# Three row buffers, squares kept apart, two bank pairs for the turned rows and another queue for g_attn in the first projection chunk of an encoder step

## The chip, the cores and the metric

The kernel runs on one core of one Trainium2 chip. The metric is the device time of one execution in microseconds (us), the median of three runs. The profile comes from one further execution. Engines: PE is TensorE (PEld its weight loads), DVE is VectorE, ACT is ScalarE, POOL is GpSimd, SP is SyncE, which only issues DMAs here.

## The reference

One layer of a hybrid encoder over 1024 prompt rows and 32 sample rows, 1024 wide, float32:

```
xn = rms_norm(x, g_attn)                                  # row by row, 1024 wide
q, k, v, qi, ki, wi, u, vs = split(xn @ w_in)             # 512,512,512,512,64,8,512,512
q, k, qi, ki = rope(...)
scores = sum_h wi_h * relu(qi_h . ki) * scale             # indexer, chunk-causal
attn = softmax attention over the top 256 keys of each query, 8 heads x 64
sgu  = gelu(u) * (W_s layer_norm(gelu(vs)) + b_s)         # 128-position chunks, W_s masked
h = x + concat(attn, sgu) @ w_out
y = rms_norm(h + (silu(hn @ w_gate) * (hn @ w_up)) @ w_down, g_final),  hn = rms_norm(h, g_ffn)
```

The sample rows attend also to a cache of 1024 earlier keys and values. Outputs are y, the new k, v, ki, and the normalised vs rows of the sample. The change touches only the first line and what stands beside it.

## The kernel before

Nothing is scheduled by a planner: each of the five engines has its own program, written out by hand, and runs it in order; semaphores join them. Everything lives in one SBUF tensor M, cut by hand into regions that later stages use again.

The 1056 rows are nine tiles of 128 (NT = 9; the last holds the 32 sample rows four times). The projection runs in seven column chunks, in the order qi, ki, vs, u, k, v, q (c = 0 to 6), and each chunk over the nine tiles. Float32 accuracy is had from float16: every operand is a high part plus the rest, and each product takes three matmuls. So a 512-wide step of `main` (L901) is 24 matmuls.

Chunk 0 (qi) also makes the normalised and turned rows xnT that all the chunks read. For each tile t:

- SP `load_x` loads 128x1024 float32 into `xs` (two buffers). It waits until `x_norm` has read tile t - 2.
- ACT `x_square` (L1263) sums the squares; what it writes elementwise goes into `xn32`, the same buffer that `x_norm` fills later, so it waits until PE has turned tile t - 2.
- POOL `x_rms` (L683, L685) makes (sum + eps) ** -0.5 with two tiny instructions.
- DVE `x_norm` (L1730) multiplies row, factor and g_attn (`gA`), into `xn32` (two buffers).
- PE `X` (L898) turns it with eight float32 transposes into PSUM banks 0 and 1. There is one such pair, so X(t) waits for `x_low` of tile t - 1.
- ACT `x_cast` (L1267) makes the high half of xnT from the bank pair, DVE `x_low` (L1735) the low half.
- PE `main` (L913) multiplies. ACT `E` (L1303) empties the bank; POOL `A` (L731 to L736) applies the rotation with four instructions; ACT `H` (L1333) casts, POOL `B` (L763) takes the low part; PE `post` (L950) turns both; ACT `R` (L1392) empties that.

Weights come in pieces of 128x1024 float32 (four to a 512-wide chunk, one for ki): SP `load_piece` (L559), ACT `piece_hi` (L436), DVE `piece_lo` (L442). The matmuls of main(0) wait for `piece_lo` of their own piece, two of eight row blocks each.

The order inside one step t of chunk 0, engine by engine: PE: X(t + 1), main(t), post(t - 2), but at t = 0 main first and then X(1); at t = 1 also 16 float16 transposes of the cached index keys (L995) and four of w_s (L1000) in bank 7. ACT: x_cast(t + 1), x_square(t + 2), the ki piece, E(t), H(t - 1), R(t - 2). POOL: x_rms(t + 2), A(t), B(t - 1). DVE: x_low(t + 1), x_norm(t + 2). Before the steps ACT does x_square(0), x_cast(0), piece_hi 0 and 1, x_square(1), piece_hi 2 and 3, and the index keys' cast (L1277); DVE does x_norm(0), x_low(0), piece_lo 0 to 3, x_norm(1). g_attn is loaded from POOL's queue (L666), with 128 rows that each repeat the same 4 KB. Four of the steps stand in a hardware loop (LOOP[0] is 2 to 6).

After chunk 0 the ki chunk (72 wide) runs in short steps. Its first steps still hold the tail of chunk 0: B(7) and post(7), then R(7), and the four vs pieces (piece_hi on ACT, two in each of its steps 0 and 1).

## Time and profile before

| | us |
|---|---|
| median of three runs | 1442.5 (1441.97 to 1443.82) |
| the profiled execution, its own time | 1444.24 |
| its span, first to last instruction | 1442.4 |
| PE busy in the span | 1288.1 (89%) |
| DVE, ACT, POOL busy | 811.7, 716.7, 495.9 |
| chunk 0, first to last matmul of `main` | 15.57 to 88.09 |

The span is what lies between the first and the last instruction; the execution's own time has 1.8 us more around it. A busy share is an average over stages with different limits, so the rows below are of chunk 0 and its edges alone. In a timeline row the first number is the start from the span's start, the second how long the row lasts (with xN, of N instructions merged), and the bracket at the end the idle time of the engine before it and what ended it. The start of the next row on an engine can lie a little before the end of the last, since matmuls and their ends overlap.

### The profile page before, as it was taken

Reading aid. Unit: us, or ns where it says so; the run is one execution under the profiler, and the core shown is the slowest. Engines: PE = TensorE matmul, PEld = TensorE weight load, DVE = VectorE, ACT = ScalarE, POOL = GpSimd, SP = SyncE. Lnnn points to the kernel's source line nnn. Section 1 sums busy time; section 2 is a strip of 40 time slices with the busy share of each in tenths; the row PEclk is TensorE's granted clock in tenths of the full one; section 3 lists DMA queues with packets and bytes.
Section 4 is the critical chain, followed back from the end, with each engine's and each line's share of the span. In section 5 each row is a group of like instructions: output and inputs, shape, how many; then the busy total and the mean of one; then the engine's idle time right before and its main releaser. Section 6 shows DMA issues by size and latency. Waiting matters only on the chain.

```text
span 1442.4 us, 29500 instructions
## 1 busy us (share of the span) xinstructions
PE 1288.1 (89%) x10636; PEld 927.3 (64%) x10636; DVE 811.7 (56%) x1495; ACT 716.7 (50%) x1408; POOL 495.9 (34%) x543
## 2 busy tenths in 40 slices
PE   4977788999996676798997999999999998999997
PEld 2443333544443445565455888888888887888886
DVE  4323675889889575896656555566555552212022
ACT  4546888787784844893434444444444441001011
POOL 4772436368258531442003333333333300000001
PEclk9989999999999579999998999999999999999999
DMA  6221001212100310114231222112222137211013
GB/s 196 89 61 35 15 1 46 59 37 82 65 17 0 87 38 16 45 31 140 88 103 41 63 58 58 43 45 58 58 58 58 29 90 206 62 63 37 0 30 91
DMA packets 81596, 86.69 MB, mean 60 GB/s; under 512 B 6768, under 2 KB 63120, under 8 KB 81520
## 3 DMA queue, kind: packets, MB, share of 16 engines
q1 hardware_dynamic: 76112, 75.07, 18.2%
q10 hardware_dynamic: 4848, 8.99, 1.7%
q0 software_dynamic: 560, 1.61, 0.4%
q8 instruction: 49, 0.80, 0.2%
q14 instruction: 27, 0.22, 0.0%
HBM read 72.34 MB, written 13.31 MB: 59 GB/s over the span
## 4 chain that ended last, share of the span: by engine, by line
PE 54%; DVE 5%; ACT 4%; issue 2%; POOL 2%; DMA 1%; SPq 1%; POOLq 0%; ACTq 0%; DVEq 0%
PE PS L1182 29%; PE PS L1239 15%; PE PS L1145 5%; DVE M L1934 1%; PE PS L1062 1%; PE PS L1039 1%; PE PS L1092 1%; DVE M L1923 1%; DMA M<-in_w_down 1%; ACT M L1524 1%; ACT M L1513 1%; SPq L647 1%; PE PS L1226 1%; PE PS L1159 0%; DMA M<-in_g_ffn 0%
## 5 line engine op out<-in xcount | busy, mean ns | idle before, releaser
L1182 PE MATMUL PS<-M 128*128 128x264 f16 x3696 | 420.8, 278 | 9.6 <-ACT M L1628 9.6
L1182 PEld LDWEIGHTS PS<-M 128*128 128x128 f16 x3696 | 363.3, 98 | 66.5 <-ACT M L1628 10.2
L913 PE MATMUL PS<-M 128*128 128x512 f16 (+1 forms) x1512 | 305.8, 363 | 3.6 <-DVE M L442 3.6
L1239 PE MATMUL PS<-M 128*128 128x256 f16 x2112 | 233.3, 274 | 6.3 <-DVE M L2148 6.3
L913 PEld LDWEIGHTS PS<-M 128*128 128x128 f16 (+1 forms) x1512 | 138.5, 103 | 153.9 <-issue 13.6
L1239 PEld LDWEIGHTS PS<-M 128*128 (+1 forms) x2112 | 207.2, 98 | 32.1 <-issue 7.3
L1815 DVE TENSOR_SCALAR_CACHE_REDUCE M<-M,small 128x384 f16<-128x384 f32 (+5 forms) x162 | 132.9, 881 | 0.8
L861 POOL TENSOR_TENSOR M<-M 128x264 f32<-128x264 f32 x44 | 34.7, 790 | 283.2 <-ACT M L1628 283.2
L683 POOL TENSOR_TENSOR small<-small 128x1 f32<-128x1 f32 x27 | 5.5, 203 | 331.5 <-ACT M L1720 237.2
L1987 DVE SCALAR_TENSOR_TENSOR M<-M 128x2048 f16<-128x2048 f32 (+1 forms) x44 | 88.9, 2025 | 36.1 <-ACT M L1566 36.1
L2148 DVE SCALAR_TENSOR_TENSOR M<-PS,M 128x256 f32 (+1 forms) x32 | 13.6, 424 | 165.5 <-PE PS L1239 165.4
L1628 ACT ACTIVATE M<-PS 128x264 f32<-128x264 f32 x132 | 51.2, 388 | 100.8 <-PE PS L1182 87.8
L1145 PE MATMUL PS<-M 128*128 128x512 f16 x384 | 84.2, 379 | 0.0
L1651 ACT ACTIVATE M<-M 128x1024 f16<-128x1024 f32 (+1 forms) x24 | 22.7, 978 | 116.8 <-PE PS L1226 82.3
L1451 ACT ACTIVATE M<-M,small 128x1056 f16<-128x1056 f32 x62 | 72.8, 1175 | 9.8 <-DVE small L1827 8.9
L1566 ACT ACTIVATE M<-M 128x2048 f16<-128x2048 f32 (+1 forms) x44 | 74.2, 1688 | 0.1
L1638 ACT ACTIVATE M<-M 128x264 f32 (+1 forms) x88 | 37.2, 423 | 70.2 <-DVE M L2072 36.2
L1062 PE MATMUL PS<-ident,M 128*128 128x128 f32 x306 | 56.5, 297 | 16.8 <-DVE M L1934 10.3
L1934 DVE TENSOR_TENSOR M<-PS,M 128x512 f16<-128x512 f32 (+3 forms) x102 | 53.4, 548 | 29.4 <-ACT M L1524 28.7
L2064 DVE TENSOR_TENSOR M<-PS,M 128x264 f32<-128x264 f32 x44 | 18.9, 431 | 83.8 <-PE PS L1182 82.3
L1145 PEld LDWEIGHTS PS<-M 128*128 128x128 f16 x384 | 37.5, 98 | 43.5
L1524 ACT ACTIVATE M<-PS 128x512 f16<-128x512 f32 (+3 forms) x102 | 47.9, 486 | 31.8 <-PE PS L1062 20.0
(177 smaller groups left out, 1943.0 us busy)
## 6 DMA issues: line engine op xcount, KB each, us to landing
M<-in_w_in SPq DMA_DIRECT2D x24, 512.0 KB, 3.7
M<-in_w_gate SPq DMA_DIRECT2D x22, 512.0 KB, 4.1
M<-in_w_up SPq DMA_DIRECT2D x22, 512.0 KB, 5.2
M<-in_w_down SPq DMA_DIRECT2D x20, 512.0 KB, 4.1
M<-in_x_prompt SPq DMA_DIRECT2D x16, 512.0 KB, 4.8
M<-in_w_out SPq DMA_DIRECT2D x8, 512.0 KB, 3.9
h_scratch<-M ACTq DMA_DIRECT2D x8, 512.0 KB, 5.1
M<-h_scratch SPq DMA_DIRECT2D x16, 256.0 KB, 7.3
```

The costliest lines, as they stand in the source:

```text
L913: last = pe.matmul(bank(b)[:, 0:w], xnT[:, ds(t, 1), k, s, :].squeeze(1), wt[wbuf(c)][:, k * w:(k + 1) * w], start=(k == 0 and i == 0), st ...
L1062: last = pe.transpose(bank(pt_bank(g))[:, i * P:(i + 1) * P], LP[j % 4][:, (b0 + i) * P:(b0 + i + 1) * P], ident[:])
L1145: last = pe.matmul(bank(2 * p + d), mixT[:, t, k, s, :], wt[d][:, k * 512:(k + 1) * 512], start=(k == 0 and i == 0), stop=(k == KT - 1 and ...
L1182: last = pe.matmul(o, wsp[x][:, zw, wb, k * P:(k + 1) * P], ablk[:, ab, za, k * HT + s * SC:k * HT + (s + 1) * SC], start=(name not in kep ...
L1239: last = pe.matmul(o[:, 0:256], cols[:, ds(m * SC + r * P, P)], wt[dc % 2][:, f, :], start=(f == 0 and i == 0), stop=(f == FT - 1 and i == 2))
L1451: act.activation(sign_out, scores[:, o:o + TOK], ACT.Sign, scale=-1.0, bias=kth[:, j:j + 1], accum_out=signs[:, i:i + 1]).then_inc(signs_s ...
L1524: act.activation(PTs[pv_count[g] % 3][:, 0, 0:x * P], bank(pt_bank(g))[:, 0:x * P], ACT.Copy).then_inc(pt_hi, 1)
L1566: act.activation(wsp[x][:, 0, 4 * half:7 if half else 4, :], tb if half else raw[x], ACT.Copy, scale=WS).then_inc(w2_hi, 1)
L1628: act.activation(buf[s], bank(BANKS[x][s]["a"])[:, 0:SC], ACT.Copy).then_inc(kept, 1)
L1815: dve.tensor_scalar(dump[x][:, 0:S], scores[:, o:o + S], kth[:, j:j + 1], None, ALU.is_ge, ALU.add, accum_out=cnt[:, j:j + 1]).then_inc(se ...
L1934: dve.tensor_tensor(r[:, 1, 0:x * P], bank(pt_bank(g))[:, 0:x * P], r[:, 0, 0:x * P], ALU.subtract).then_inc(pt_ready, 1)
L1987: dve.scalar_tensor_tensor(out=wsp[x][:, 1, b, :], in0=tb if half else raw[x], scalar=WS, in1=wsp[x][:, 0, b, :], op0=ALU.mult, op1=ALU.su ...
```

## The change

In chunk 0 `xs` and `xn32` have three buffers in place of two; the squares go into a buffer of their own, `xsq`, and the small sums into three sets. The turned rows go in turns into banks 0, 1 and banks 6, 7. With that the orders are new:

- PE: X(0), X(1), then in each step main(t), X(t + 2), post(t - 2). The index keys' transposes stay at t = 1, before main(1). The four of w_s, which use bank 7, go to step 1 of the ki chunk, before its main.
- ACT: x_square(0), piece_hi 0, x_square(1), piece_hi 1, x_cast(0), piece_hi 2, x_square(2), x_cast(1), piece_hi 3, the index keys. In step t: E(t), x_cast(t + 2), x_square(t + 4), H(t - 1), R(t - 2); x_square(3) at the head of step 0, the ki piece at the head of step 3. The w_s cast goes to the end of step 1 of the ki chunk.
- POOL: x_rms(0), (1), (2), then its DMA issues and the index keys' low part, x_rms(3), and in step t x_rms(t + 4), A(t), B(t - 1).
- DVE: x_norm(0), piece_lo 0, x_norm(1), piece_lo 1, x_low(0), piece_lo 2, x_norm(2), x_low(1), piece_lo 3, then x_norm(t + 3), x_low(t + 2) in step t; the vs pieces before the w_s low part.
- SP: x 0, piece 0, x 1, pieces 1 and 2, x 2, piece 3, the rotation table, x 3 and on. A load waits for x_norm of tile t - 3.
- g_attn is loaded from ACT's queue, ahead of all else there. Chunk 0 has no hardware loop.

```diff
--- before.py
+++ after.py
@@ -138,8 +138,9 @@
         vn = view(RB, oV, [NT, 2, 512], F16)
-        xs = [view(RB, oV + 4096 * i, [D], F32) for i in range(2)]
-        xn32 = [view(RB, oV + 8192 + 4096 * i, [D], F32) for i in range(2)]
+        xs = [view(RB, o, [D], F32) for o in (oV, oV + 4096, oS + 8192)]
+        xn32 = [view(RB, o, [D], F32) for o in (oV + 8192, oV + 12288, oS + 12288)]
+        xsq = view(RB, oS + 16384, [D], F32)
         gA = view(RB, oK, [D], F32)
@@ -211,6 +212,7 @@
         ssq, ms, rstd = ([tiny(1) for _ in range(2)] for _ in range(3))
+        xssq, xms, xrstd = (v + [tiny(1)] for v in (ssq, ms, rstd))
         bs = tiny(GROUPS)
@@ -247,7 +249,7 @@
         w_split = sem("w_split")
-        x_loaded = [sem(f"x{i}_loaded") for i in range(2)]
+        x_loaded = [sem(f"x{i}_loaded") for i in range(3)]
         x_squared, x_rstd, x_normed = sem("x_squared"), sem("x_rstd"), sem("x_normed")
@@ -404,7 +406,7 @@
-        LOOP = {c: (2, 6) if c == 0 else (NT, NT) if NAMES[c] == "vs" else (2, 8) for c in range(NC)}
+        LOOP = {c: (NT, NT) if c == 0 or NAMES[c] == "vs" else (2, 8) for c in range(NC)}
         FLUSHED = (1, NC - 1)
@@ -458,7 +460,10 @@
-            return t // 2 + (PACK if isinstance(t, int) and t == LAST else 1)
+            return t // 3 + (PACK if t == LAST else 1)
+        def x_bank(t):
+            return PSf[:, 3072 * (t % 2):3072 * (t % 2) + D]
@@ -559,21 +564,22 @@
-            def load_x(t, rep):
-                p = rep % 2
-                if not isinstance(t, int) or t >= 2:
-                    sp.wait_ge(x_normed, t - 1)
+            def load_x(t):
+                if t >= 3:
+                    sp.wait_ge(x_normed, t - 2)
                 rows = rows_of(t)
                 for r in range(P // rows):
-                    sp.dma_start(xs[p][r * rows:(r + 1) * rows], x_rows(t)).then_inc(x_loaded[p], 16)
-            for i in range(first_piece[1]):
-                load_piece(i)
-                if i == 1:
-                    sp.dma_start(xs[1], x_rows(1)).then_inc(x_loaded[1], 16)
+                    sp.dma_start(xs[t % 3][r * rows:(r + 1) * rows], x_rows(t)).then_inc(x_loaded[t % 3], 16)
+            load_piece(0)
+            load_x(1)
+            load_piece(1)
+            load_piece(2)
+            load_x(2)
+            load_piece(3)
             sp.dma_start(cs, a["rope"].rearrange("(t p) r c -> p t r c", p=P)).then_inc(cs_loaded, 16)
-            for t in range(2, NT):
-                load_x(t, t)
+            for t in range(3, NT):
+                load_x(t)
                 if t == 3:
@@ -663,7 +669,6 @@
         def _(pool):
-            pool.dma_start(gA, a["g_attn"][0:1, :].broadcast_to([P, D])).then_inc(gA_loaded, 16)
             pool.memset(ident[:], 0.0).then_inc(fill, 1)
@@ -684,11 +689,16 @@
-            def x_rms(t, rep):
-                rms(x_squared, x_meansq, x_rstd, t, rep % 2)
-            x_rms(0, 0)
-            x_rms(1, 1)
+            def x_rms(t):
+                i = t % 3
+                pool.wait_ge(x_squared, t + 1)
+                pool.tensor_tensor(xms[i], xssq[i], rms_eps[:, 0:1], ALU.add).then_inc(x_meansq, 1)
+                pool.wait_ge(x_meansq, t + 1)
+                pool.tensor_tensor(xrstd[i], xms[i], mhalf[:, 0:1], ALU.pow).then_inc(x_rstd, 1)
+            x_rms(0)
+            x_rms(1)
+            x_rms(2)
             pool.dma_start(ws32, a["w_s"][0].rearrange("g i j -> i g j")).then_inc(ws_loaded, 16)
@@ -700,6 +710,7 @@
             pool.dma_start(bitf, a["bit_values"]).then_inc(bits_loaded, 16)
+            x_rms(3)
             pool.wait_ge(cs_loaded, 16)
@@ -787,8 +798,8 @@
                 def step(t, rep, c=c):
-                    if c == 0 and t_below(t, rep, LAST - 1):
-                        x_rms(t + 2, rep)
+                    if c == 0 and t + 4 < NT:
+                        x_rms(t + 4)
                     if NAMES[c] == "vs":
@@ -889,13 +900,12 @@
-            def X(t, rep):
-                p = rep % 2
+            def X(t):
                 pe.wait_ge(x_normed, t + 1)
-                if not isinstance(t, int) or t:
-                    pe.wait_ge(x_lo, t)
+                if t >= 2:
+                    pe.wait_ge(x_lo, t - 1)
                 for k in range(KT):
-                    last = pe.transpose(PSf[:, k * P:(k + 1) * P], xn32[p][:, k * P:(k + 1) * P], ident[:])
+                    last = pe.transpose(x_bank(t)[:, k * P:(k + 1) * P], xn32[t % 3][:, k * P:(k + 1) * P], ident[:])
                 last.then_inc(x_turned, 1)
@@ -978,23 +988,18 @@
-            X(0, 0)
+            X(0)
+            X(1)
             for c in range(NC):
                 def step(t, rep, c=c):
-                    if c == 0 and isinstance(t, int) and t == 0:
-                        main(c, t, rep)
-                        X(1, 1)
-                        return
-                    if c == 0 and t_below(t, rep, LAST):
-                        X(t + 1, rep + 1)
-                    if c == 0 and isinstance(t, int) and t == 1:
+                    if c == 0 and t == 1:
                         pe.wait_ge(kic_ready, 1)
                             last.then_inc(post_done, 1)
+                    if c == 1 and isinstance(t, int) and t == 1:
                         pe.wait_ge(ws_loaded, 16)
@@ -1005,6 +1010,8 @@
                     main(c, t, rep)
+                    if c == 0 and t + 2 < NT:
+                        X(t + 2)
                     if NAMES[c] == "vs":
@@ -1255,24 +1262,30 @@
         def _(act):
-            def x_square(t, rep):
-                p = rep % 2
-                act.wait_ge(x_loaded[p], n_x_loads(t) * 16)
-                if not isinstance(t, int) or t >= 2:
-                    act.wait_ge(x_turned, t - 1)
-                act.activation(xn32[p], xs[p], ACT.Square, scale=D ** -0.5, accum_out=ssq[p]).then_inc(x_squared, 1)
-            def x_cast(t, rep):
+            act.dma_start(gA, a["g_attn"][0:1, :].broadcast_to([P, D])).then_inc(gA_loaded, 16)
+            def x_square(t):
+                act.wait_ge(x_loaded[t % 3], n_x_loads(t) * 16)
+                if t:
+                    act.wait_ge(x_squared, t)
+                if t >= 3:
+                    act.wait_ge(x_meansq, t - 2)
+                act.activation(xsq, xs[t % 3], ACT.Square, scale=D ** -0.5, accum_out=xssq[t % 3]).then_inc(x_squared, 1)
+            def x_cast(t):
                 act.wait_ge(x_turned, t + 1)
-                act.activation(xnT[:, ds(t, 1), :, 0, :].squeeze(1),
-                               PSf[:, 0:D].rearrange("p (k n) -> p k n", k=KT), ACT.Copy).then_inc(x_hi, 1)
-            x_square(0, 0)
-            x_cast(0, 0)
-            for i in range(first_piece[1]):
-                piece_hi(act, i)
-                if i == 1:
-                    x_square(1, 1)
+                act.activation(xnT[:, t, :, 0, :], x_bank(t).rearrange("p (k n) -> p k n", k=KT),
+                               ACT.Copy).then_inc(x_hi, 1)
+            x_square(0)
+            piece_hi(act, 0)
+            x_square(1)
+            piece_hi(act, 1)
+            x_cast(0)
+            piece_hi(act, 2)
+            x_square(2)
+            x_cast(1)
+            piece_hi(act, 3)
             act.wait_ge(kic_loaded, 16)
@@ -1457,14 +1470,18 @@
                     if c == 0:
-                        if t_below(t, rep, LAST):
-                            x_cast(t + 1, rep + 1)
-                        if t_below(t, rep, LAST - 1):
-                            x_square(t + 2, rep)
-                    if NAMES[c] != "vs":
+                        if t == 0:
+                            x_square(3)
+                        if t == 3:
+                            piece_hi(act, first_piece[1])
+                    elif NAMES[c] != "vs":
                         next_pieces(c, t)
                     E(c, t, rep)
+                    if c == 0 and t + 2 < NT:
+                        x_cast(t + 2)
+                    if c == 0 and t + 4 < NT:
+                        x_square(t + 4)
                     if searching(c, t):
@@ -1489,6 +1506,7 @@
                                            ACT.Copy).then_inc(post_evac, 1)
+                    if c == 1 and isinstance(t, int) and t == 1:
                         act.wait_ge(ws_turned, 1)
@@ -1724,43 +1742,43 @@
         def _(dve):
-            def x_norm(t, rep):
-                p = rep % 2
+            def x_norm(t):
                 dve.wait_ge(x_rstd, t + 1)
-                dve.scalar_tensor_tensor(out=xn32[p], in0=xs[p], scalar=rstd[p], in1=gA, op0=ALU.mult,
+                if t >= 3:
+                    dve.wait_ge(x_turned, t - 2)
+                dve.scalar_tensor_tensor(out=xn32[t % 3], in0=xs[t % 3], scalar=xrstd[t % 3], in1=gA, op0=ALU.mult,
                                          op1=ALU.mult).then_inc(x_normed, 1)
-            def x_low(t, rep):
+            def x_low(t):
                 dve.wait_ge(x_hi, t + 1)
-                dve.tensor_tensor(xnT[:, ds(t, 1), :, 1, :].squeeze(1),
-                                  PSf[:, 0:D].rearrange("p (k n) -> p k n", k=KT),
-                                  xnT[:, ds(t, 1), :, 0, :].squeeze(1), ALU.subtract).then_inc(x_lo, 1)
+                dve.tensor_tensor(xnT[:, t, :, 1, :], x_bank(t).rearrange("p (k n) -> p k n", k=KT),
+                                  xnT[:, t, :, 0, :], ALU.subtract).then_inc(x_lo, 1)
             dve.wait_ge(gA_loaded, 16)
-            x_norm(0, 0)
-            x_low(0, 0)
-            for i in range(first_piece[1]):
+            x_norm(0)
+            piece_lo(dve, 0)
+            x_norm(1)
+            piece_lo(dve, 1)
+            x_low(0)
+            piece_lo(dve, 2)
+            x_norm(2)
+            x_low(1)
+            piece_lo(dve, 3)
+            for t in range(NT):
+                if t + 3 < NT:
+                    x_norm(t + 3)
+                if t + 2 < NT:
+                    x_low(t + 2)
+                if t == 3:
+                    piece_lo(dve, first_piece[1])
+            for i in range(first_piece[2], first_piece[3]):
                 piece_lo(dve, i)
-            x_norm(1, 1)
-            def step(t, rep):
-                if t_below(t, rep, LAST):
-                    x_low(t + 1, rep + 1)
-                if t_below(t, rep, LAST - 1):
-                    x_norm(t + 2, rep)
-                if isinstance(t, int) and t == 0:
-                    for i in range(first_piece[1], first_piece[2]):
-                        piece_lo(dve, i)
-            steps(dve, 0, step, hi=6)
             dve.wait_ge(ws_hi, 1)
             dve.memset(wmT[CHUNK:P, :, :, 0:CHUNK].rearrange("p s g n -> p (s g) n"), 0.0).then_inc(ws_ready, 1)
-            for i in range(first_piece[2], first_piece[3]):
-                piece_lo(dve, i)
```

## Rows read from the trace of the kernel before

**Rows 1.** The page's chain that ended last: shares of the span by engine.

```profile
PE 54%; DVE 5%; ACT 4%; issue 2%; POOL 2%; DMA 1%; SPq 1%; POOLq 0%; ACTq 0%; DVEq 0%
```

**Rows 2.** Windows: window, its length, busy of PE, PEld, DVE, ACT, POOL, then clock, DMA share, GB/s.

```profile
8.00:15.50 7.50, 1.94 (x8) 1.57 (x8) 3.71 (x4) 3.49 (x4) 0.00 (x0) 1.00 1.07 388
...
28.80:33.20 4.40, 4.33 (x29) 4.21 (x30) 1.99 (x3) 3.23 (x5) 2.73 (x3) 0.50 0.39 119
...
95.80:102.60 6.80, 4.37 (x64) 4.16 (x64) 2.36 (x2) 4.69 (x10) 4.66 (x10) 0.73 0.49 130
```

**Rows 3.** Timeline, PE, from the first product to that of tile 1.

```profile
15.57 7.99 PE L913 MATMUL PS<-M 128*128 128x512 f16 x24 [3.60 <-DVE M L442]
...
23.39 1.04 PE L898 MATMUL PS<-ident,M 128*128 128x128 f32 x8
28.87 1.97 PE L898 MATMUL PS<-ident,M 128*128 128x128 f32 x8 [4.44 <-DVE M L1730]
30.63 1.91 PE L995 MATMUL PS<-ident,M 128*128 128x128 f16 x16
32.34 1.06 PE L1000 MATMUL PS<-ident,M 128*128 128x128 f32 x4
33.19 6.05 PE L913 MATMUL PS<-M 128*128 128x512 f16 x24
```

**Rows 4.** Timeline, DVE, of the start.

```profile
8.61 1.28 DVE L1730 SCALAR_TENSOR_TENSOR M<-M,small 128x1024 f32<-128x1024 f32 x1 [8.61 <-DMA M<-in_g_attn]
...
14.21 2.35 DVE L442 SCALAR_TENSOR_TENSOR M<-M 128x1024 f16<-128x1024 f32 x2
...
19.22 3.15 DVE L1730 SCALAR_TENSOR_TENSOR M<-M,small 128x1024 f32<-128x1024 f32 x1
```

**Rows 5.** Timeline, ACT, the start, a product emptied, pieces in the ki chunk.

```profile
4.48 1.06 ACT L1263 ACTIVATE M<-M 128x1024 f32<-128x1024 f32 x1 [2.45 <-DMA M<-in_x_prompt]
5.44 0.19 ACT L1263 ACTIVATION_READ_ACCUMULATOR M<-M 128x1 f32 x1
12.01 1.02 ACT L1267 ACTIVATE M<-PS 128x1024 f16<-128x1024 f32 x1 [6.39 <-PE PS L898]
...
67.88 0.60 ACT L1303 ACTIVATE M<-PS 128x512 f32<-128x512 f32 x1 [2.95 <-PE PS L913]
...
97.79 1.99 ACT L436 ACTIVATE M<-M 128x1024 f16<-128x1024 f32 x2
```

**Rows 6.** Timeline, PE, later steps of chunk 0 and its end.

```profile
47.20 1.09 PE L898 MATMUL PS<-ident,M 128*128 128x128 f32 x8 [1.47 <-DVE M L1730]
...
62.50 5.34 PE L913 MATMUL PS<-M 128*128 128x512 f16 x24
67.68 0.61 PE L950 MATMUL PS<-ident,M 128*128 128x128 f16 x8
69.15 1.09 PE L898 MATMUL PS<-ident,M 128*128 128x128 f32 x8 [0.87 <-DVE M L1730]
70.08 5.34 PE L913 MATMUL PS<-M 128*128 128x512 f16 x24
...
82.75 5.34 PE L913 MATMUL PS<-M 128*128 128x512 f16 x24
...
95.79 1.03 PE L950 MATMUL PS<-ident,M 128*128 128x128 f16 x8 [6.07 <-POOL M L763]
```

**Rows 7.** Timeline, POOL, instructions of tiles 1, 3 and 7.

```profile
18.89 2.39 POOL L696 TENSOR_TENSOR M<-M 128x1024 f16<-128x1024 f32 x1 [0.91 <-ACT M L1277]
...
45.28 0.55 POOL L685 TENSOR_TENSOR small<-small 128x1 f32<-128x1 f32 x1
46.37 1.91 POOL L731 TENSOR_TENSOR M<-M 128x512 f32<-128x512 f32 x1 [0.54 <-ACT M L1303]
...
83.18 1.27 POOL L731 TENSOR_TENSOR M<-M 128x512 f32<-128x512 f32 x1 [1.95 <-ACT M L1303]
...
87.11 1.15 POOL L763 TENSOR_TENSOR M<-M 128x512 f16<-128x512 f32 x1
```

## The prediction

> **What bounds the kernel now.** I read the page first, then the windows over chunk 0, then the timelines of PE, DVE, ACT and POOL there. The chain that ended last is PE for 54% of the span [rows 1], and before the attention the five engines hand each tile on in a fixed order, so what chunk 0 gains at its end every later stage starts earlier by. The reader is to see two things in chunk 0. First, its start: the product of tile 0 runs from 15.57 to 23.56, but that of tile 1 starts only at 33.19 and ends at 39.24 [rows 3]. Between them lies a gap of 4.44 us in which X(2) waits for x_norm, the transposes after it take 1.97 where eight warm ones take 1.04, and the clock is at 0.50, its level of 1.2 GHz, from 28.8 to 33.2 [rows 2, 3]. Second, the steady part: main to post 5.18 (62.50 to 67.68), post 0.45 to 0.61, X to main 0.93 (69.15 to 70.08), so 6.6 us of PE work in a step, while this one took 7.58 with 0.87 of waiting [rows 6]. The last product ends at 82.75 + 5.34 = 88.09.
>
> Below, T(t) is the end of main(t). Before: T(0) 23.56, T(1) 39.24, T(8) 88.09.
>
> **The start, with the change.** g_attn now travels beside x 0. Each is 0.52 MB, and at the 388 GB/s of [rows 2] that is 1.35 us. Tile 0 was seen at 4.48 [rows 5]; it comes at 4.48 if g_attn stays behind it, at 5.8 if they share evenly. I take 5.2, in the middle, with g_attn by 5.8. The squares take 1.15 (4.48 to 5.63, [rows 5]), x_rms 0.9 (an estimate: 0.55 for L685 in [rows 7], the rest for L683 and two waits), and so x_norm(0) starts at 7.4 where it waited for g_attn until 8.61 [rows 4]. Later loads come in SP's order at 1.35 each, the index keys' 0.26 MB among them: piece 0 at 7.1, x 1 at 9.1, piece 1 at 10.5, piece 2 at 11.8, x 2 at 13.2, piece 3 at 14.5. With 1.0 for a cast or a piece on ACT [rows 5], 1.2 for a piece on DVE and 1.28 for x_norm [rows 4]:
> ACT: piece 0 to 8.1, squares 1 to 10.3, piece 1 to 11.5, x_cast(0) to 12.5, piece 2 to 13.5, squares 2 to 14.6, x_cast(1) to 15.6, piece 3 to 16.5, index keys to 17.5.
> DVE: x_norm(0) to 8.7, piece 0 to 9.9, x_norm(1) to 12.6, piece 1 to 13.8, x_low(0) to 15.0, piece 2 to 16.2, x_norm(2) to 17.5, x_low(1) to 18.7, piece 3 to 19.9.
> PE: main(0) starts at 15.1, about where it did. Its matmuls again begin at half the rate; 7.99 us from there would be 23.1. One thing may hold its last six: POOL's index keys (2.39 us) held x_norm to 3.15 in place of 1.28 before [rows 4, 7], and in the same way would put piece 3 to 21.8. Six warm matmuls of 0.22 (5.18 over 24) from there are also 23.1. So T(0) is 23.1, 0.5 earlier.
> Then X(2) 0.93, and the 16 float16 transposes, for which I take 1.2 (twice post's 0.61, [rows 6]; 1.71 cold, [rows 3]), and main(1) at the full rate, 5.18: T(1) = 23.1 + 0.9 + 1.2 + 5.2 = 30.4. That is 8.8 earlier. Of it 0.5 comes from main(0), some 7.5 from what lies between the products (9.6 before, 2.1 now) and 0.8 from main(1) at one rate. This is where three buffers and two bank pairs pay: x_norm(2) is done at 17.5, and x_low(1) at 18.7, long before PE asks.
>
> **The steps, with the change.** What is late next is POOL. ACT now runs E(t), x_cast(t + 2), x_square(t + 4), and POOL runs x_rms(t + 4) ahead of A(t). X(t + 2) ends at T + 1.0, x_cast at T + 2.0, the squares at T + 3.1; A(t), whose input stood in SBUF at T + 0.6 [rows 5], waits behind x_rms until T + 4.0. A takes 3.93 (83.18 to 87.11) and B 1.15 [rows 7]: B(t - 1) is done at T(t) + 9.1. post(t - 2) in step t needs it, so T(t + 1) is the later of T(t) + 6.6 (PE's own work) and T(t - 1) + 9.1 + 0.45 + 5.2 = T(t - 1) + 14.8.
> T(2) = 30.4 + 0.93 + 5.2 = 36.6 (no post). T(3) = 30.4 + 14.8 = 45.2, with PE waiting 1.9 us for post(0). T(4) = 51.8 by PE. T(5) = 60.0 by POOL, T(6) = 66.6 by either. From tile 5 on there is no x_rms and PE sets the pace: T(7) = 73.2, T(8) = 73.2 + 5.7 = 78.9 (no X in its step). From T(1) to T(8) this is 48.5 us, as before (48.85): PE's old waits for x_norm go, waits for POOL come in. Gain at T(8): 9.2.
>
> **The edges.** Moving w_s to the ki chunk puts four transposes (0.85 from 32.34 to 33.19, up to 1.06), one cast on ACT and a low part on DVE there. PE waits in that chunk (6.07 us before post(7), 4.37 busy of 6.80 after it, [rows 2, 6]), and E of ki tile 1 waits for the vs pieces until 99.8 [rows 5], so I count 0.2, between 0 and 1.7 (1.06 on PE and a cast of 0.6 on ACT, none hidden). The loop gone, the third x_squared wait and the ACT issue of one DMA I count at 0: the issue lies in ACT's wait for x 0 (2.45 idle, [rows 5]), and at worst costs as much as its like on SP, under 0.5. The SP order costs nothing later: x(t + 4) may be loaded from x_norm(t + 1) on, three steps ahead. 0.5 goes for semaphore delays that I left out of T(3) and T(5). Sum: 9.2 - 0.2 - 0.5 = 8.5 us. The profiled execution goes from 1444.24 to 1435.7, its span from 1442.4 to 1433.9. The profile's time is 1.7 above the median, so the median comes to 1442.5 - 8.5 = 1434.0.
>
> **Rivals.**
> (a) DVE takes the memory path that it shares with POOL. x_norm(t + 3) starts in the instant in which x_rms ends, and so does POOL's first A instruction. In the trace the one that came second stood still: L731 took 1.91 in place of 1.27 beside x_norm at 45.87, and x_norm 3.15 beside POOL's 2.39 [rows 4, 7]. If POOL is first, x_norm waits, and has four microseconds to spare; that is my forecast. If DVE is first, A loses up to 1.28 in each of steps 0 to 4: B at T + 10.4, T(3) 46.5, T(4) 53.1, T(5) 62.6, T(6) 69.6, T(8) 81.9. The gain is then 3 less, 1437.0; for half of it 1435.5. The Trainium skill has this as a rule (SBUF — State Buffer, Who interferes with whom): a DVE instruction with two SBUF inputs and a GpSimd one that reads SBUF exclude each other, and issue order decides. The two stretched rows agree; who issues first here they don't show.
> (b) The start is later. If x 1 or the pieces land 1.5 to 3 us later than the even rate says, main(0) is that much later, and the gain 5.5 to 7: 1435.5 to 1437. The Trainium skill says that each DMA engine takes the queues that have work in turn (DMA: Bandwidth & Descriptors, Queues, rings and completion order). By that x 0 and g_attn share evenly and the sum's 5.2 becomes 5.8; main(0) hardly moves, since x_low(0) waits for the later x 1.
> (c) No wait for POOL at all (ACT or POOL quicker than I add up): all steps of 6.6 give T(8) 75.3 and 1430.4. Against it: the order of the two programs leaves no way around x_rms.
> (d) The other side, slower: PE's new waits for POOL let its clock fall. It fell to 0.50 after 4.44 us of waiting; after 1.47 the next eight transposes took 1.09, the full rate [rows 2, 3, 6]; nothing in these rows stands between. My longest wait is 1.9. A main at half the clock costs its 5.18 once more, so two of them take the gain and from there on it is slower; with the three behind the waits cold it is 15.5 more: 1434.0 + 15.5 = 1449.5.
> (e) The change doesn't do what it says, as far as g_attn goes: it still lands at 8.6. Then x_norm(0) is 1.2 late, x_norm(1) isn't, and the result moves by under 1: 1434.8.
>
> **How the numbers follow.** Forecast, with (e) in it: 0.60, 1432.5 to 1436. (a) 0.14, (b) with more loss down to a gain of 3: 0.12, (c) 0.06, (d) 0.04, and 0.04 for a gain that the later stages give back. The range 1431.0 to 1438.5 takes in the forecast, (a), most of (b) and half of (c). No change that a measurement of this kernel can tell means within 0.2%, 2.9 us. Faster by more than that: 0.90; within: 0.06; slower: 0.04.
>
> **What would show it.** In the changed trace: x_norm(0) near 7.4; main(0) near 15; main(1) starting near 25 in place of 33.19 with no gap over 2 us before it; PE's waits in chunk 0 ending with POOL's L763 instruction, not with x_norm, the longest at post(0), near 38; T(8) near 79; and the ki chunk as long as it was. I am wrong if main(1) starts after 28, if chunk 0's steps average over 7.5 us, or if the first projection ends 9 us earlier and the kernel doesn't.

## The result and the profile after

| | before | after |
|---|---|---|
| median of 20 runs | 1444.06 us | 1440.42 us |
| ratio, with its 95% interval | | 0.9969 (0.9960 to 0.9978) |
| profiled execution, its own time | 1444.24 | 1443.37 |
| its span | 1442.4 | 1441.6 |
| end of chunk 0, T(8) | 88.09 | 83.89 |

One of the changed kernel's twenty runs fell into a slow state (1723.32 us at a granted clock of 0.74) and is left out of the ratio; without it the median is 1440.37.

The change makes the kernel faster by 0.31%, 4.5 us by the ratio. I had said 8.5, and a median of 1434.0 in a range of 1431.0 to 1438.5; it is 1440.42, outside. The sign was right. Of the 6.4 us between 1434.0 and 1440.42, about 1.6 are the kernel before, whose median over twenty runs is 1444.06 where three runs had given 1442.5; the rest is gain that didn't come. A little under half of the gain went missing, and chunk 0 alone accounts for it: T(8) was to come at 78.9 and came at 83.89, 5.0 late.

The timeline of PE in the changed kernel (start, how long the row lasts, what; in brackets the idle time before and what ended it):

```profile
13.61 1.97 PE L908 MATMUL PS<-ident,M 128*128 128x128 f32 x8 [1.45 <-DVE M L1749]
16.01 7.34 PE L923 MATMUL PS<-M 128*128 128x512 f16 x24 [0.42 <-DVE M L1754]
23.19 1.04 PE L908 MATMUL PS<-ident,M 128*128 128x128 f32 x8
24.06 1.06 PE L999 MATMUL PS<-ident,M 128*128 128x128 f16 x16
24.96 5.34 PE L923 MATMUL PS<-M 128*128 128x512 f16 x24
...
36.19 1.04 PE L908 MATMUL PS<-ident,M 128*128 128x128 f32 x8
40.26 0.88 PE L960 MATMUL PS<-ident,M 128*128 128x128 f16 x8 [3.03 <-POOL M L774]
40.93 6.80 PE L923 MATMUL PS<-M 128*128 128x512 f16 x24
...
54.07 1.04 PE L908 MATMUL PS<-ident,M 128*128 128x128 f32 x8
58.10 1.03 PE L960 MATMUL PS<-ident,M 128*128 128x128 f16 x8 [2.99 <-POOL M L774]
58.93 6.34 PE L923 MATMUL PS<-M 128*128 128x512 f16 x24
...
78.55 5.34 PE L923 MATMUL PS<-M 128*128 128x512 f16 x24
91.58 1.04 PE L960 MATMUL PS<-ident,M 128*128 128x128 f16 x8 [6.07 <-POOL M L774]
```

The first half is what the change is for: main(1) starts at 24.96 in place of 33.19, and the 4.44 us gap ahead of X(2) is gone ([rows 3] against the third and fifth row). T(1) is 30.30, 8.9 earlier. From there to T(8) a step takes 7.66 on average, which is over the 7.5 that the prediction named as a sign of being wrong. In step 2 and step 4, PE waits 3 us for POOL's low part (B, now L774) before post, and the product behind each wait takes 6.80 and 6.34 in place of 5.34. The windows of the same trace show the clock there (window, length, busy of PE, PEld, DVE, ACT, POOL, clock, DMA):

```profile
25.00:33.00 8.00, 8.00 (x45) 4.14 (x42) 4.73 (x4) 3.71 (x6) 5.59 (x6) 1.00 0.42 133
33.00:40.20 7.20, 4.23 (x24) 2.26 (x22) 4.00 (x3) 5.79 (x10) 6.70 (x8) 1.00 0.36 87
40.20:47.60 7.40, 7.34 (x33) 3.49 (x34) 2.28 (x1) 1.59 (x2) 6.64 (x7) 0.77 0.15 58
47.60:58.10 10.50, 7.51 (x50) 4.47 (x48) 5.40 (x4) 7.26 (x11) 7.16 (x8) 0.97 0.18 51
58.10:65.10 7.00, 7.00 (x32) 3.49 (x33) 2.28 (x1) 1.02 (x1) 6.58 (x7) 0.80 0.01 2
```

It is 1.00 up to the first wait, 0.77 and 0.80 behind the two waits. These are averages: in shorter windows of the same trace it is 0.57 from 40.2 to 42 and 0.53 from 42 to 44, and 1.00 again from 44 on; behind the second wait it is 0.50 from 58.1 to 60, 0.77 to 62, and then 1.00. So TensorE ran for some microseconds at the lower of its two levels, 1.2 GHz, and then again at 2.4 GHz. What made the waits so long stands in POOL's timeline for one step, with the x_norm of DVE beside it:

```profile
33.61 0.55 POOL L697 TENSOR_TENSOR small<-small 128x1 f32<-128x1 f32 x1
34.13 1.27 POOL L742 TENSOR_TENSOR M<-M 128x512 f32<-128x512 f32 x1
35.36 1.71 POOL L743 TENSOR_TENSOR M<-M 128x256 f32<-128x256 f32 x1
37.03 0.71 POOL L744 TENSOR_TENSOR M<-M 128x256 f32<-128x256 f32 x1
37.82 1.26 POOL L747 TENSOR_TENSOR M<-M 128x512 f32<-128x512 f32 x1
39.05 1.15 POOL L774 TENSOR_TENSOR M<-M 128x512 f16<-128x512 f32 x1
...
34.20 2.28 DVE L1749 SCALAR_TENSOR_TENSOR M<-M,small 128x1024 f32<-128x1024 f32 x1 [0.71 <-POOL small L697]
```

x_rms ends at 34.16. A's first instruction starts at 34.13, x_norm at 34.20, and x_norm needs 2.28 where it takes 1.28 alone: it stood until 35.4. Then A's second instruction, of the same shape as the third, takes 1.71 against 0.71: it stood until x_norm was through. A takes 4.92 (34.13 to 39.05), not 3.93 [rows 7]. The same pair of lengths, 2.28 and 1.70 or 1.71, stands in each of the steps 0 to 4.

### The profile page after: what moved, and what is told of

Read it like the earlier page. It is cut to its first block, busy times and chain, and to the rows that moved or that the text cites. A ratio compares the mean times of both kernels' runs of the same rounds, so it can differ in the third digit from the quotient of the medians.

```text
span 1441.6 us, 29366 instructions
## 1 busy us (share of the span) xinstructions
PE 1293.2 (90%) x10636; PEld 928.2 (64%) x10636; DVE 816.8 (57%) x1495; ACT 717.5 (50%) x1408; POOL 498.9 (35%) x542
## 4 chain that ended last, share of the span: by engine, by line
PE 55%; DVE 5%; ACT 4%; issue 2%; POOL 1%; DMA 1%; SPq 1%; POOLq 0%; ACTq 0%; DVEq 0%
PE PS L1189 29%; PE PS L1246 15%; PE PS L1152 6%; DVE M L1952 1%; PE PS L1069 1%; PE PS L1046 1%; DVE M L1941 1%; PE PS L1099 1%; ACT M L1542 1%; DMA M<-in_w_down 1%; ACT M L1531 1%; SPq L653 1%; PE PS L1233 1%; PE PS L1166 0%; PE PS L1066 0%
## 5 line engine op out<-in xcount | busy, mean ns | idle before, releaser
L1189 PEld LDWEIGHTS PS<-M 128*128 128x128 f16 x3696 | 363.2, 98 | 66.6 <-ACT M L1646 10.2
L923 PE MATMUL PS<-M 128*128 128x512 f16 (+1 forms) x1512 | 309.4, 366 | 0.5 <-DVE M L1754 0.4
L1046 PE MATMUL PS<-M 128*128 128x512 f16 (+3 forms) x240 | 56.5, 361 | 9.5 <-DVE small L1941 8.1
```

The source lines that it names most:

```text
L923: last = pe.matmul(bank(b)[:, 0:w], xnT[:, ds(t, 1), k, s, :].squeeze(1), wt[wbuf(c)][:, k * w:(k + 1) * w], start=(k == 0 and i == 0), st ...
L1046: last = pe.matmul(PSf[:, l_bank(j) * 512 + c0:l_bank(j) * 512 + c0 + n], qT[:, t, s, hd, :], key[:, hd, c0:c0 + n], start=(s == 0 and hd ...
L1189: last = pe.matmul(o, wsp[x][:, zw, wb, k * P:(k + 1) * P], ablk[:, ab, za, k * HT + s * SC:k * HT + (s + 1) * SC], start=(name not in kep ...
```

## The experiments

Each was timed in five rounds against the kernel before. The first four, the next four and the last three rows are groups, each timed together on one chip beside the kernel before (median 1445.70, 1444.61 and 1445.09), so medians are best compared within a group. T(8) is the end of chunk 0 in the row's own profile. Most medians are of six runs that spread over 5 to 9 us, so a difference of one or two microseconds between two of them means nothing.

| kernel | median us | ratio (95%) | T(8) |
|---|---|---|---|
| the change, once more | 1439.72 | 0.9962 (0.9948 to 0.9977) | 85.38 |
| x_rms last on POOL | 1432.44 | 0.9901 (0.9881 to 0.9920) | 75.93 |
| x_norm kept from A | 1437.19 | 0.9943 (0.9927 to 0.9959) | 79.76 |
| PE's waits filled | 1436.10 | 0.9937 (0.9921 to 0.9953) | 81.21 |
| x_rms last, once more | 1431.70 | 0.9912 (0.9893 to 0.9931) | 75.40 |
| x_rms last, g_attn by SP | 1431.31 | 0.9915 (0.9900 to 0.9931) | 75.87 |
| x_rms last, one bank pair | 1436.10 | 0.9936 (0.9920 to 0.9952) | 77.96 |
| x_rms last, two buffers | 1431.45 | 0.9903 (0.9884 to 0.9922) | 75.25 |
| x_rms last, two buffers, squares in xn32 (old SBUF) | 1432.07 | 0.9896 (0.9874 to 0.9918) | 75.35 |
| the row above, one bank pair as well | 1432.59 | 0.9907 (0.9889 to 0.9926) | 78.09 |
| before, g_attn by ACT | 1444.77 | 0.9999 (0.9986 to 1.0013) | 86.89 |

**The change once more.** No edit.

> The changed kernel itself, unaltered, profiled and timed once more. In its first profile two products after PE waits of 3.03 and 2.99 us took 6.80 and 6.34 us in place of 5.34, the first vs product 6.93, and the profiled execution came to 1443.4 against a median of 1440.4. If the size of the loss after a wait is a matter of where the wait meets the clock, this profile has the same two waits at post(0) and post(2), within 0.2 us, but products of other lengths after them, and the end of chunk 0 lies 1 us or more from 83.9. If the loss is fixed by the code, all lengths agree within 0.1. Ratio to before again about 0.997 in both.

```profile
40.23 1.03 PE L960 MATMUL PS<-ident,M 128*128 128x128 f16 x8 [3.05 <-POOL M L774]
41.06 7.84 PE L923 MATMUL PS<-M 128*128 128x512 f16 x24
...
59.27 0.62 PE L960 MATMUL PS<-ident,M 128*128 128x128 f16 x8 [2.99 <-POOL M L774]
59.73 7.03 PE L923 MATMUL PS<-M 128*128 128x512 f16 x24
```

PE's timeline: the same two waits to 0.02 us, and behind them 7.84 and 7.03. The wait is fixed by the code, its price in clock isn't: the two products are 2.46 us longer than 5.34 each in the first profile and 4.19 in this one, and T(8) is 1.5 later.

**x_rms last on POOL.** This is the better version of the change.

```diff
-                    if c == 0 and t + 4 < NT:
-                        x_rms(t + 4)
                     ...
                     lagged(not_vs(B), c, t, rep, 1)
+                    if c == 0 and t + 4 < NT:
+                        x_rms(t + 4)
```

> POOL's order in chunk 0 is A(t), B(t - 1), x_rms(t + 4) in place of x_rms(t + 4), A(t), B(t - 1). Theory: the gain was lost because A waits behind x_rms (2.5 us, since the squares now come after E and x_cast) and because x_norm, released together with A, then holds A's second instruction (1.70 in place of 0.73). Then here post(0) and post(2) no longer wait 3 us, no product of chunk 0 exceeds 5.4 after tile 1, the last product of chunk 0 ends at 74.5 to 76.5 in place of 83.9, and the kernel is 7 to 9 us faster than the changed one (ratio to before about 0.991). Rival: PE's waits come from something else on POOL or ACT (H, R); then the waits stay above 2 us and the ratio stays near 0.997.

```profile
31.43 5.34 PE L923 MATMUL PS<-M 128*128 128x512 f16 x24
37.48 0.61 PE L960 MATMUL PS<-ident,M 128*128 128x128 f16 x8
37.93 5.34 PE L923 MATMUL PS<-M 128*128 128x512 f16 x24
...
50.85 0.62 PE L960 MATMUL PS<-ident,M 128*128 128x128 f16 x8 [0.21 <-POOL M L774]
...
70.59 5.34 PE L923 MATMUL PS<-M 128*128 128x512 f16 x24
```

```profile
38.71 1.71 POOL L743 TENSOR_TENSOR M<-M 128x256 f32<-128x256 f32 x1
```

PE's timeline, and one line of POOL's: post(0) follows X(4) at once, no later wait in the steps exceeds 0.24, every product from tile 1 on takes 5.34. 7.3 us faster than the change, T(8) 9.5 earlier than in the profile beside it. The collision is still there (L743 again takes 1.71), but POOL now begins A when the product is emptied, and has the time.

**x_norm kept from A.**

```diff
                 dve.wait_ge(x_rstd, t + 1)
+                if t == 4:
+                    dve.wait_ge(r_ready, 1)
+                if t >= 5:
+                    dve.wait_ge(sub_done, t - 4)
```

POOL raises `r_ready` at the end of each A and `sub_done` at the end of each B, so x_norm of tile 4 waits for the end of A(0) and that of tile t for B(t - 5).

> x_norm of tiles 4 to 8 waits until POOL has done the B of its step, so that DVE's two-input instruction and POOL's A never lie side by side. If the collision is what stretches L743 to 1.70, all four A instructions take 3.93 in place of 4.95, B is done 1.0 earlier, PE waits at post(0) and post(2) fall from 3.0 to about 2.0 and 1.5, and chunk 0 ends 2 us earlier by this alone and up to 2.4 more where the clock holds, at 78.5 to 81.5. The kernel is then 2 to 5 us faster than the changed one. Rival: POOL's A is slow for another reason, L743 stays at 1.7 and nothing moves (ratio 0.997).

```profile
34.37 1.27 POOL L742 TENSOR_TENSOR M<-M 128x512 f32<-128x512 f32 x1
35.59 0.73 POOL L743 TENSOR_TENSOR M<-M 128x256 f32<-128x256 f32 x1
...
38.30 1.16 POOL L774 TENSOR_TENSOR M<-M 128x512 f16<-128x512 f32 x1
```

```profile
39.52 0.62 PE L960 MATMUL PS<-ident,M 128*128 128x128 f16 x8 [2.05 <-POOL M L774]
39.97 5.34 PE L923 MATMUL PS<-M 128*128 128x512 f16 x24
...
54.74 0.62 PE L960 MATMUL PS<-ident,M 128*128 128x128 f16 x8 [1.45 <-POOL M L774]
```

POOL's and PE's timelines: L743 is back at 0.73, A at 3.93. PE waits 2.05 and 1.45, about what I had worked out without the collision (1.9 and 1.6), and the clock holds behind both (1.00 in the windows from 36 to 47 and from 54 to 68). This kernel is my forecast's picture of the change: T(8) 79.76 against 78.9, and a gain of 8.2 us by its ratio, where I had said 8.5. It is 2.5 us faster than the change by the medians; the two ratios' intervals overlap, but its interval lies below that of the change's twenty runs (0.9960 to 0.9978).

**PE's waits filled.**

```diff
                         X(t + 2)
+                    if c == 0 and t in (2, 4):
+                        pe.wait_ge(evac_done, t)
+                        for k in range(12):
+                            pe.matmul(bank(2 + (t + 1) % 2)[:, 0:512], xnT[:, t, k % 8, 0, :],
+                                      wh[0][:, (k % 8) * 512:(k % 8 + 1) * 512], start=True, stop=True)
```

> The changed kernel with 12 matmuls more (2.6 us at the full clock, their result is overwritten by the next product) ahead of post(0) and of post(2), in the place in which PE waited 3.03 and 2.99 us. POOL's timing is untouched. If it is the wait that lets the clock fall, both products behind them (6.80 and 6.34 us) take 5.34, chunk 0 ends about 2.4 earlier, at 81.3 to 81.7, and the median falls by 1 to 2.5. If the clock falls for another reason, the products stay long and the time is that of the changed kernel. If the added matmuls cost time by themselves, it is slower by up to 5.

```profile
37.06 2.75 PE L1018 MATMUL PS<-M 128*128 128x512 f16 x12
40.29 0.62 PE L960 MATMUL PS<-ident,M 128*128 128x128 f16 x8 [0.47 <-POOL M L774]
40.74 5.34 PE L923 MATMUL PS<-M 128*128 128x512 f16 x24
...
56.92 5.34 PE L923 MATMUL PS<-M 128*128 128x512 f16 x24
```

```profile
36.00:41.00 5.00, 4.53 (x32) 2.66 (x31) 1.71 (x2) 3.23 (x6) 4.84 (x7) 1.00 0.66 192
41.00:49.00 8.00, 7.85 (x47) 4.20 (x46) 3.23 (x2) 4.14 (x7) 5.98 (x6) 1.00 0.03 11
```

PE's timeline and two windows. With matmuls in the wait whose result the next product overwrites, post(0) starts when it did (40.29 against 40.26), the products behind both waits take 5.34, and the clock stays at 1.00. L743 takes 1.71 here too, so the collision is left as it was. T(8) is 81.21, 2.7 earlier than in the first profile and 4.2 than in the second; the median falls by 3.6, more than the 1 to 2.5 expected, and here too the ratio's interval lies below that of the change's twenty runs. So the clock's fall is due to the waits.

**The base once more, and g_attn by SP.** The five kernels below are built on the one with x_rms last.

> The kernel with POOL's order A, B, x_rms, unaltered, as the base of the three kernels beside it. Ratio to before 0.990 again (0.988 to 0.992), chunk 0 ends at 75.9, and the four PE waits of 0.15 to 0.21 us stand where they stood. If the first measurement was luck, the ratio is nearer 0.996.

```profile
15.90 4.50 PE L923 MATMUL PS<-M 128*128 128x512 f16 x18 [0.43 <-DVE M L1754]
21.77 1.47 PE L923 MATMUL PS<-M 128*128 128x512 f16 x6 [1.37 <-DVE M L444]
```

T(8) 75.40, ratio 0.9912; the first measurement holds. PE's timeline shows how main(0) ends: its last six matmuls wait 1.37 for the low part of piece 3 (L444).

```diff
-            act.dma_start(gA, a["g_attn"][0:1, :].broadcast_to([P, D])).then_inc(gA_loaded, 16)
             ...
             sp.dma_start(xs[0], x_rows(0)).then_inc(x_loaded[0], 16)
+            sp.dma_start(gA, a["g_attn"][0:1, :].broadcast_to([P, D])).then_inc(gA_loaded, 16)
```

> That base with g_attn loaded from SP's queue right behind x 0, in place of ACT's queue beside it. If the two queues took turns and so put x 0 at 6.6 us in place of 4.5, then x 0 is back near 4.5 here, g_attn follows by 1.3 to 2 us and x_norm(0) starts at 6.5 to 7.5 in place of 8.8. The product of tile 0 doesn't gain by it, since x_norm(1) and piece 1 stand ahead of x_low(0) and x 1 comes when it came: main(0) starts within 0.5 us of where it did and the kernel takes the same time (within 1 us). Rival: what stands in front of main(0) hangs on x 0, and main(0) and the whole kernel are 1.5 to 2 us earlier.

ACT, DVE and PE in this kernel:

```profile
4.34 1.06 ACT L1273 ACTIVATE M<-M 128x1024 f32<-128x1024 f32 x1 [2.33 <-DMA M<-in_x_prompt]
...
6.93 1.28 DVE L1749 SCALAR_TENSOR_TENSOR M<-M,small 128x1024 f32<-128x1024 f32 x1 [6.93 <-DMA M<-in_g_attn]
...
13.96 1.97 PE L909 MATMUL PS<-ident,M 128*128 128x128 f32 x8 [3.66 <-DVE M L1749]
16.35 4.86 PE L924 MATMUL PS<-M 128*128 128x512 f16 x18 [0.43 <-DVE M L1754]
```

x 0 is there at 4.34 and x_norm(0) starts at 6.93, 1.9 before the change's 8.80. Nothing comes of it: main(0) starts at 16.35 (15.90 in the base), since X(1) waits for x 1, and its last six matmuls wait for piece 3 until 22.23. The time is the same.

**One bank pair.** x_bank gives banks 0 and 1 for every tile, and X(t) waits for x_low of tile t - 1.

> That base with the turned rows of every tile in banks 0 and 1, X(t) waiting for x_low of tile t - 1. If the gain comes from the third buffers and the new order, the one pair costs only at the start: X(1) waits for x_low(0), main(0) is 1.5 to 2.5 us later, the steps after tile 1 keep their 6.5 to 6.8 us, and the kernel is 1.5 to 2.5 us slower than the base. Rival: the second pair carries the gain; then PE waits for x_low in each step and the kernel is 5 us or more slower than the base.

```profile
16.01 1.94 PE L908 MATMUL PS<-ident,M 128*128 128x128 f32 x8 [3.82 <-DVE M L1754]
17.74 7.29 PE L923 MATMUL PS<-M 128*128 128x512 f16 x24
```

PE's timeline: X(1) waits for x_low(0) and main(0) starts 1.8 us later. After tile 1 the steps are the old ones. T(8) is 2.6 later, the median 4.4, where 1.5 to 2.5 were expected.

**Two buffers, then all of the old SBUF layout, then one bank pair as well.** Here t % 3 becomes t % 2 for rows and norms, with the waits one tile shorter; in the next kernel the squares also go back into xn32:

```diff
-                if t:
-                    act.wait_ge(x_squared, t)
+                if t >= 2:
+                    act.wait_ge(x_turned, t - 1)
                 ...
-                act.activation(xsq, xs[t % 2], ...
+                act.activation(xn32[t % 2], xs[t % 2], ...
```

> That base with two buffers for rows and two for norms, as before, the squares still in their own buffer and two bank pairs. If what counts is that x_square no longer writes the buffer which x_norm fills, with the order that this allows, the third buffers bring under 1 us: x 2 is loaded after x_norm(0), piece 3 behind it, and x_norm(2) is done before PE has ended main(0). Rival: the third buffers carry it; then a gap in front of X(2) or main(1) opens again, 2 us or more, and the kernel is slower than the base by as much.

> The new order with POOL's A, B, x_rms, and the memory of the kernel before: two buffers for rows, two for norms, and the squares written into the buffer that x_norm fills. Two bank pairs stay. If the gain comes from the order alone, the time is that of the same kernel with three buffers (ratio to before 0.990 to 0.991, chunk 0 ends at 75.4 to 76), since x_square(t + 4) needs only X(t + 2), which PE runs right behind main(t). Rival: the squares' own buffer is what frees the order; then ACT's x_square waits, a gap of 1 us or more opens in the steps, and the kernel is 3 us or more slower.

> The same with one bank pair too, so that no memory is added to the kernel before at all. By the one-pair kernel with three buffers, which was 2.8 us later at the end of chunk 0 and about 4 us slower, this one is as slow: chunk 0 ends at 78.3 to 79, ratio to before 0.993 to 0.994, still faster than the change as given. Rival: the parts need each other, and with all of the old memory the steps stall as they did; then the ratio is near 1.

T(8) is 75.25 and 75.35 for the first two, as in the base, and the ratios 0.9903 and 0.9896. With x_rms last, the third buffers and the squares' buffer bring nothing that can be seen; the order does it. With one bank pair too, T(8) is 78.09, close to the 78.3 expected and 2.7 later than its neighbour's, but the median is only 0.5 above the neighbour's, and the ratio 0.9907 misses the expected 0.993 to 0.994, where the other one-pair kernel was 4.4 above its base. The pair's worth at the end of the kernel, between 0.5 and 4.4, stays open; in chunk 0 it is 2.6 to 2.7. This last kernel keeps the memory of the kernel before, but for the third set of the small sums, and gains 0.93%, where the change as given gains 0.31 and 0.38%.

**Before, with g_attn by ACT's queue alone.**

> The kernel before with one part of the change alone: g_attn from ACT's queue. If x 0 and g_attn take turns, x 0 is there at 6.6 in place of 4.5, x_norm(0) starts at 8.8 (8.61 before) and the kernel takes the same time, within 1 us of before. Rival: the load from POOL's queue was what held the start, and the kernel gains 1 us or more.

```profile
6.66 1.06 ACT L1262 ACTIVATE M<-M 128x1024 f32<-128x1024 f32 x1 [4.20 <-DMA M<-in_x_prompt]
...
8.86 1.28 DVE L1730 SCALAR_TENSOR_TENSOR M<-M,small 128x1024 f32<-128x1024 f32 x1 [8.86 <-POOL small L684]
```

x 0 comes at 6.66 where it came at 4.48 [rows 5], so x_norm(0) waits now for the squares, until 8.86 against 8.61 [rows 4]. Ratio 0.9999: this part of the change does nothing to the time. T(8) is 86.89 all the same, 1.2 before 88.09: the product of tile 0 took 7.04 in this profile and 7.99 in the other, that of tile 1 5.55 and 6.05. So about a microsecond of T(8) can differ between two single profiles for the start alone.

## Why the prediction was wrong

T(t) as forecast and in the first profile of the changed kernel:

| t | 0 | 1 | 2 | 3 | 4 | 5 | 6 | 7 | 8 |
|---|---|---|---|---|---|---|---|---|---|
| forecast | 23.1 | 30.4 | 36.6 | 45.2 | 51.8 | 60.0 | 66.6 | 73.2 | 78.9 |
| measured | 23.35 | 30.30 | 36.35 | 47.73 | 54.23 | 65.27 | 71.76 | 78.26 | 83.89 |

- The start held at T(0) and T(1), and by a sum with wrong terms in it (ACT and DVE, the first profile of the changed kernel):

```profile
6.61 1.06 ACT L1273 ACTIVATE M<-M 128x1024 f32<-128x1024 f32 x1 [4.15 <-DMA M<-in_x_prompt]
...
19.35 2.47 DVE L444 SCALAR_TENSOR_TENSOR M<-M 128x1024 f16<-128x1024 f32 x1
```

- x 0 was there at 6.61, not at 5.2 nor within my bound of 5.8. The even share of the two queues is what the Trainium skill describes (DMA: Bandwidth & Descriptors, Queues, rings and completion order: each DMA engine serves the queues with work in turn), and the run with both loads in one queue agrees, 4.34; but I gave the doubled transfer 1.3 us, and it was 2.1. In one queue the second load came 2.6 after the first, at 6.93, so the pair needs that long either way: what I had too high was the rate, 388 GB/s, taken from 8 to 15.5 us, where that run moved 309 and 281 GB/s in the windows from 2.3 to 4.34 and from 4.34 to 6.93. x_norm(0) started at 8.80, near the 8.6 of rival (e) though for another reason.
- That it cost nothing has another cause than the start of main(0), which came at 16.01 and not at 15.1. The last six matmuls of main(0) wait for piece 3, and its low part was through at 21.82, for my 21.8. Here two errors cancelled, and that is luck: the piece began at 19.35, not at 18.7, and POOL's index keys held it for 1.25 (2.47 in place of 1.22), not for 1.87. With it T(0) came at 23.35 for 23.1.
- Two slips in the working changed nothing. The start's own terms (5.2 + 1.15 + 0.9) give 7.25 for x_norm(0), not 7.4; and in rival (a) T(4) + 16.1 and T(5) + 6.6 both give 69.2 for T(6), not 69.6, so that its T(8) is 81.5 and its time 1436.6.
- T(2), and that POOL's x_rms ahead of A would make post(0) and post(2) wait, held. With x_rms last all of these waits go (7.3 us by the medians). I had seen this rule of order and priced its waits at 1.9 and 1.6; they were 3.03 and 2.99.
- **The step that failed first** is in rival (a): "If POOL is first, x_norm waits, and has four microseconds to spare; that is my forecast." POOL was first, by 0.07 us in the step shown, and lost 1.0 all the same, because x_norm, once held by A's first instruction, was next in line and held the second. So the forecast put at nothing a cost that it had priced, at up to 1.28 a step, only for the other order. I had asked who begins and not who follows. The Trainium skill's rule (SBUF — State Buffer, Who interferes with whom) names the pair of instructions rightly, and the trace agrees in both directions: 2.28 for 1.28, then 1.71 for 0.71. By that rule, applied to each instruction in turn, POOL was bound to lose once whoever began, since it had four of them in a row, and it did in all five steps. The kernel with x_norm kept from A shows the size: waits back to 2.05 and 1.45. In step 3 POOL lost another 0.4, which I had not reckoned with: x_rms's second instruction took 0.95 in place of 0.55 (51.05) while DVE made the low part of the ki piece (50.84 to 51.59), an instruction with two inputs as well.
- **The second failed step** is rival (d), priced at 4 in 100 on "my longest wait is 1.9". The wait of 3.0 lay between the 1.47 that left the clock alone and the 4.44 that didn't, and it fell. I took the two losses as separate, and one triggers the other: the 1.0 lost to the collision is what carried the wait far enough, for at 2.05, with x_norm kept from A, the clock held. The filled wait shows the clock's part, 2.7 to 4.2 us of chunk 0 and 3.6 of the median; a main never went cold for its whole length, at most 2.5 us were lost in one where my price for the rival was 5.2 each, and the kernel stayed on the fast side.
- The edges held. The ki chunk, from T(8) to the first vs product, takes 28.07 before and 28.45 after (112.34), the wait of 6.07 is the same [rows 6], and no cost of w_s can be told: the ki chunk of the kernel before with g_attn by ACT, where w_s didn't move, takes 28.50.
- What a single profile says of the end was overrated. From T(8) to the end of the span nearly the same code takes 1354.3 before and 1357.7 after, and in the eleven other profiles from 1349.8 (x_rms last, once more) to 1358.0 (one bank pair), in no order with T(8). So the profiled execution of the changed kernel gains 0.9 where the ratio says 4.5. Much of it goes with the rate of TensorE: from the first vs product to the end the thirteen profiles have the same matmuls, within a few that are missing from the records, and PE is busy with them for 1201.5 to 1211.1 us. It is least (1201.5 to 1202.5) in the three shortest tails, whose granted clock over the span is 0.962 to 0.964, and most (1211.0 and 1211.1) in the changed kernel's first profile and in that with two buffers, at 0.951 and 0.953; in both of these the first vs product took 6.93, and 5.34 in the changed kernel's second. The longest tail, that of the one-pair kernel (1358.0 with 1206.6 busy, clock 0.962), doesn't fit this, and what lies behind it stays open.

Of the 5.0 by which T(8) missed, 2.5 are the two products below the full clock (1.46 and 1.00) and 0.6 the transposes ahead of them (0.67 and 0.83 from their start to the product's, where 0.45 is usual). The waits themselves are 2.5 longer than worked out (3.03 for 1.9 and 2.99 for 1.6), and 0.6 came back in steps that were a little shorter than forecast.

## What to carry to other kernels

When a buffer is added so that one engine may run ahead, write down for every other engine what now stands in front of its urgent instruction: here a step with time to spare (x_rms) was put before the one with none (A), and moving it behind was worth more than the whole change as given (7.3 us, where the change gains 4.5 and 5.5 by its two ratios). Where two engines exclude each other on memory, look at the instruction behind the first one too: here the engine that started first lost as much as the other, 1.0 us, and it was the one on which TensorE waited. And a new wait on TensorE is to be priced twice, once for itself and once for the clock behind it.

## What the runs showed of the hardware

- Waits of PE in otherwise busy stretches: after 1.45, 1.47 and 2.05 us the next product ran at the full rate, after 2.99, 3.03 and 3.05 it was 1.0 to 2.5 us longer in all four cases, by other amounts in the same kernel. With the wait filled by matmuls it ran at the full rate (5.34).
- A DVE instruction with two inputs in SBUF and a row of POOL ones interleave one by one, POOL, DVE, POOL: x_norm took 2.28 in place of 1.28 and POOL's next instruction 1.71 in place of 0.73, in all five such steps of the changed kernel.
- Two loads of 0.52 MB issued at 0.73 and 0.74 on two queues (SP's and ACT's) put the first tile at 6.6 us; with both in SP's queue it came at 4.34 and the second load at 6.93, and with g_attn in POOL's queue it came at 4.48.
